# Attention of a last mixer: two-operation scaling, a new order of a query tile's steps, the last tile woven into the output projection

## The diff under test

The scaling on GpSimd (L2582) gets a second operation, a product with 1.0. The steps of a tile change places: the first turn of a tile comes after the next unit's swap, the second turn and the values come later, the split of a tile's result one unit later, and the second half's exponential and divide fall into the next unit. The values go to bank 3 and no longer to bank 6. GpSimd's product with the cosine waits for the projection's unit and not for the swap, and writes to a buffer of its own. What is left of the attention after 88 ticks is handed to `mix_out`, where TensorE takes 2 ticks after every second slice of the first two units and all the rest after slice 6 of 0 to 7, and ScalarE and VectorE run the rest ahead of their own work; `mix_out` then takes its accumulators from two banks and not from four.

```diff
--- before.py
+++ after.py
@@ -2319,6 +2319,10 @@
         self.clock[name] += 1
         return more
 
+    def finish(self, name, eng):
+        while self.advance(name, eng):
+            pass
+
     def tick(self, eng, n=1):
         name = [e for e in self.programs if self.engines[e] is eng][0]
         for _ in range(n):
@@ -2340,6 +2344,7 @@
     sink_of = [h for g in range(2) for j in range(4) for h in (8 * g + j, 8 * g + 4 + j)]
     place = lambda i: c.a(place_c(8 + i if i < 2 else i - 2), NL)
     tmp = lambda i: c.a(o["T"] + (i % 2) * NL, NL)
+    own_part = lambda i: c.a(SPARE + (i % 2) * NL, NL)
     s = lambda a, lo=0, n=NK: c.a(o["S"] + (a % 4) * NK + lo, n)
     pt = lambda a, lo=0, n=NK: c.a(o["PT"] + (a % 2) * NK + lo, n)
     partner = c.MS[:, 0:P]
@@ -2392,14 +2397,13 @@
             for t in range(4):
                 mm = pe.transpose(c.bank(3, P, t * P), c.a(o["VT"] + i * NL + t * P, P), c.ID[:])
             mm.then_inc(*v_turned.up())
-        for t in range(10):
+        for t in range(9):
             begin = 33 + 8 * t
             yield from steps.until("pe", begin)
             if t < 8:
                 swap(pe, 2 + t)
-            if 1 <= t <= 8:
-                yield from steps.until("pe", begin + 1)
-                turn(pe, 2 * t - 1)
+            if t:
+                turn(pe, 2 * t - 2)
             if t < 8:
                 yield from steps.until("pe", begin + 2)
                 own(pe, (2, 3), masked.at(2 * t + 1))
@@ -2411,9 +2415,11 @@
                         mm = pe.matmul(c.bank(2 + 2 * r + j // 2, 256, (j % 2) * 256), c.a(o["Q"] + t * NL + j * P, P, *q),
                                        c.a(o["K"] + (t // 4) * (NL + P) + j * P, 2 * WIN, *q), start=True, stop=True)
                 mm.then_inc(*scores.up())
-            if 1 <= t <= 8:
-                yield from steps.until("pe", begin + 3)
-                own(pe, (6,), low.at(t))
+            if t:
+                yield from steps.until("pe", begin + 4)
+                turn(pe, 2 * t - 1)
+                yield from steps.until("pe", begin + (6 if t < 7 else 4))
+                own(pe, (3,), low.at(t))
                 pe.wait_ge(*pt_a.at(2 * t))
                 pe.wait_ge(*pt_v.at(2 * t))
                 if t == 1:
@@ -2423,12 +2429,9 @@
                     for z in range(2):
                         for r in range(2):
                             kv = 2 * ((t - 1) // 4) + r
-                            mm = pe.matmul(c.bank(6, P, j * P, 64 * r, 64 * r + 64), c.a(o["V"] + (j + z) * 256 + kv * 64, 64),
+                            mm = pe.matmul(c.bank(3, P, j * P, 64 * r, 64 * r + 64), c.a(o["V"] + (j + z) * 256 + kv * 64, 64),
                                            pt(r, (2 * j + z) * P, P), start=(z == 0), stop=(z == 1))
                 mm.then_inc(*values.up())
-            if t < 8:
-                yield from steps.until("pe", begin + 7)
-                turn(pe, 2 * t)
 
     def exp(act, a):
         act.wait_ge(*neg.at(a + 1))
@@ -2449,31 +2452,27 @@
         act.activation(cos, s(0, NL, NL), ACT.Sin).then_inc(*wave.up())
         for t in range(10):
             begin = 33 + 8 * t
+            yield from steps.until("act", begin)
+            if t >= 2:
+                act.wait_ge(*values.at(t - 1))
+                act.activation(xh[:, (t - 2) * NL:(t - 1) * NL], c.bank(3), ACT.Copy).then_inc(*high.up())
             if 1 <= t <= 8:
-                yield from steps.until("act", begin + 1)
+                exp(act, 2 * t - 1)
+                copy_a(act, 2 * t - 2)
+                yield from steps.until("act", begin + 3)
                 copy_a(act, 2 * t - 1)
             if t < 8:
                 yield from steps.until("act", begin + 4)
                 exp(act, 2 * t)
-            if 1 <= t <= 8:
-                act.wait_ge(*values.at(t))
-                act.activation(xh[:, (t - 1) * NL:t * NL], c.bank(6), ACT.Copy).then_inc(*high.up())
-            if t < 8:
-                yield from steps.until("act", begin + 5)
-                exp(act, 2 * t + 1)
-                yield from steps.until("act", begin + 7)
-                copy_a(act, 2 * t)
 
     def rope(dve, i):
         dve.wait_ge(*swapped.at(i + 1))
         if i == 0:
             dve.wait_ge(*tables.at(1))
-        if i >= 2:
-            dve.wait_ge(*roped.at(i - 1))
         dve.tensor_tensor(tmp(i), c.bank(2), sin, ALU.mult).then_inc(*sined.up())
         dve.wait_ge(*sined.at(i + 1))
         dve.wait_ge(*cosined.at(i + 1))
-        dve.tensor_tensor(place(i), place(i), tmp(i), ALU.add).then_inc(*roped.up())
+        dve.tensor_tensor(place(i), own_part(i), tmp(i), ALU.add).then_inc(*roped.up())
 
     def mask(dve, a):
         dve.wait_ge(*scores.at(a // 2 + 1))
@@ -2538,25 +2537,23 @@
             yield from steps.until("dve", begin)
             if t < 8:
                 rope(dve, 2 + t)
+            if t >= 2:
+                dve.wait_ge(*high.at(t - 1))
+                q = slice((t - 2) * NL, (t - 1) * NL)
+                dve.tensor_tensor(xl[:, q], c.bank(3), xh[:, q].bitcast(F32), ALU.subtract).then_inc(*low.up())
             if 1 <= t <= 8:
-                yield from steps.until("dve", begin + 1)
-                copy_v(dve, 2 * t - 1)
+                copy_v(dve, 2 * t - 2)
+                divide(dve, 2 * t - 1)
             if t < 8:
                 yield from steps.until("dve", begin + 3)
                 mask(dve, 2 * t)
+            if 1 <= t <= 8:
+                copy_v(dve, 2 * t - 1)
+            if t < 8:
                 yield from steps.until("dve", begin + 4)
                 mask(dve, 2 * t + 1)
-            if 1 <= t <= 8:
-                dve.wait_ge(*high.at(t))
-                q = slice((t - 1) * NL, t * NL)
-                dve.tensor_tensor(xl[:, q], c.bank(6), xh[:, q].bitcast(F32), ALU.subtract).then_inc(*low.up())
-            if t < 8:
-                yield from steps.until("dve", begin + 5)
+                yield from steps.until("dve", begin + 6)
                 divide(dve, 2 * t)
-                yield from steps.until("dve", begin + 6)
-                divide(dve, 2 * t + 1)
-                yield from steps.until("dve", begin + 7)
-                copy_v(dve, 2 * t)
 
     steps = Steps(c, pe=pe_chain, act=act_chain, dve=dve_chain)
     block = c.stage()
@@ -2570,35 +2567,25 @@
 
     @block.gpsimd
     def _(pool):
-        for t in range(-2, 8):
+        for t in range(-2, 9):
             i = t + 2
-            pool.wait_ge(*swapped.at(i + 1))
-            if i == 0:
-                pool.wait_ge(*wave.at(2))
-            pool.tensor_tensor(place(i), place(i), cos, ALU.mult).then_inc(*cosined.up())
-            for a in (2 * t, 2 * t + 1) if t >= 0 else ():
+            if i < 10:
+                pool.wait_ge(*put.at(i + 1 if i < 2 else i + 3))
+                if i == 0:
+                    pool.wait_ge(*wave.at(2))
+                if i >= 2:
+                    pool.wait_ge(*roped.at(i - 1))
+                pool.tensor_tensor(own_part(i), place(i), cos, ALU.mult).then_inc(*cosined.up())
+            for a in (2 * t - 1, 2 * t):
+                if not 0 <= a < 16:
+                    continue
                 pool.wait_ge(*rec.at(a + 1))
                 for j in range(4):
-                    ins = pool.tensor_scalar(s(a, j * 256, 256), s(a, j * 256, 256), col(REC, a, j, 1), None, ALU.mult)
+                    ins = pool.tensor_scalar(s(a, j * 256, 256), s(a, j * 256, 256), col(REC, a, j, 1), 1.0, ALU.mult, ALU.mult)
                 ins.then_inc(*normed.up())
 
     linear(c, args, xp, KT, 12, NL, ready, lambda j: put.at(j + 1), scalar, tick=steps.tick, slots=2)
-
-    @block.tensor
-    def _(pe):
-        while steps.advance("pe", pe):
-            pass
-
-    @block.scalar
-    def _(act):
-        while steps.advance("act", act):
-            pass
-
-    @block.vector
-    def _(dve):
-        while steps.advance("dve", dve):
-            pass
-    return lambda k: low.at(k + 1)
+    return lambda k: low.at(k + 1), steps
 
 
 FFN2_EMB = 2 * KT * NL * 2 + 4 * NL + 2 * D + 2 * NL
@@ -2615,8 +2602,8 @@
         with c.room(A3["END"]) as c.high:
             c.border = 0
             ready = normalize(c, squares, lambda k, q: c.vec("gain10", k), xp)
-            done = chain_c(c, args, xp, ready, xh, xl)
-            squares = mix_out(c, args, (xh, xl, NL), done, y, "b_o")
+            done, steps = chain_c(c, args, xp, ready, xh, xl)
+            squares = mix_out(c, args, (xh, xl, NL), done, y, "b_o", steps)
     c.high = None
     return squares, y
 
@@ -2746,7 +2733,7 @@
     return scaled.at(KT)
 
 
-def mix_out(c, args, xp, ready, dst, bias=None):
+def mix_out(c, args, xp, ready, dst, bias=None, steps=None):
 
     squares = Squares(c, KT, NL, D)
     done = c.mark("act", KT)
@@ -2764,7 +2751,25 @@
     def vector2(dve, j):
         if j >= 2:
             squares.add(dve, j - 1)
```

(20 more changed lines are left out.)

## What the kernel has to compute

```python
def mixer_c(hn, pos, w_qkv, b_qkv, sinks, w_o, b_o):
    proj = (hn @ w_qkv + b_qkv).astype(F32)
    q = rope(proj[..., :C_Q].reshape(b, s, C_HEADS, C_HD), pos)
    k = rope(proj[..., C_Q:C_Q + C_KV].reshape(b, s, C_KV_HEADS, C_HD), pos)
    v = proj[..., C_Q + C_KV:].reshape(b, s, C_KV_HEADS, C_HD)
...
    def block(args):
...
        sc = jnp.einsum('btkgd,bskd->bkgts', qj, kj) * scale
        sc = jnp.where(valid, sc, -jnp.inf)
        m = jnp.maximum(jnp.max(sc, -1), sink)
        pr = jnp.exp(sc - m[..., None])
        den = jnp.sum(pr, -1) + jnp.exp(sink - m)
        pr = pr / den[..., None]
        return jnp.einsum('bkgts,bskd->btkgd', pr, vj)
...
    return o.astype(hn.dtype) @ w_o + b_o
```

## The kernel as it stood

| what | before |
|---|---|
| TensorE products busy, of the span | 3229.4 us, 93% |
| VectorE / ScalarE / GpSimd busy | 45% / 34% / 6% |
| 2850 to 2930 us: TensorE busy in each 20 us | 15.03, 15.03, 15.01, 16.07 us |
| the same, granted TensorE clock | 0.84 |
| granted clock by 1 us, 2884 to 2887 / 2888 to 2894 us | 1.00 / 0.50 |
| 2960 to 2970 / 2970 to 2980 us: TensorE busy | 2.98 / 9.12 us |
| the same, granted clock | 0.50 / 0.67 |
| one mask (L2485) / its maximum (L2487) | 1222 / 1220 ns |
| one exponential of 128x256 (L2437), 4 to a half tile | 493 ns |
| copy of a turned half, VectorE (L2502) / ScalarE (L2444) | 690 / 597 ns |

### Profiler output for the unedited kernel

How to read it: one execution, slowest core, us unless ns; L and a number is a source line. 1 busy time by engine, 2 the same in 40 slices (tenths; PEclk the granted TensorE clock), 3 DMA queues, 4 the chain that set the end, 5 groups by cost and what they waited for, 6 DMA issues and landing times.

```text
span 3468.8 us, 42192 instructions
## 1 busy us (share of the span) xinstructions
PE 3229.4 (93%) x17354; PEld 2542.6 (73%) x17354; DVE 1550.0 (45%) x2331; ACT 1167.3 (34%) x1892; POOL 193.2 (6%) x222
## 2 busy tenths in 40 slices
PE   7898899999999899999998899999999887899998
PEld 5655587887888656778887677878888665688886
DVE  2145535434445345464555453254444455354444
ACT  3134433313223234343334532233223333332232
POOL 0012200000000012100000010000000024100000
PEclk9899999999999899999998899899999888899998
DMA  6500013333112200122222101122222110122221
GB/s 242 211 18 1 1 49 143 112 117 139 61 61 90 82 10 1 49 85 97 97 91 72 53 32 43 37 79 103 93 96 97 59 49 25 67 98 92 97 97 55
DMA packets 74030, 269.26 MB, mean 78 GB/s; under 512 B 9064, under 2 KB 9832, under 8 KB 72560
## 3 DMA queue, kind: packets, MB, share of 16 engines
q1 hardware_dynamic: 73840, 266.57, 21.8%
HBM read 264.44 MB, written 2.10 MB: 77 GB/s over the span
## 4 chain that ended last, share of the span: by engine, by line
PE 83%; DVE 8%; ACT 3%; issue 3%; DMA 2%; POOL 1%; SPq 0%; POOLq 0%; ACTq 0%; DVEq 0%
PE PS L393 62%; PE PS L1285 2%; PE PS L1262 2%; PE PS L1188 2%; PE PS L480 2%; DVE room L1468 1%; PE PS L1272 1%; POOL room L2582 1%; PE PS L585 1%; PE PS L1242 1%; DMA RING<-in_stream 1%; PE PS L640 1%; DMA room<-in_w_ada 1%; PE PS L2905 1%; DVE H L2799 1%
## 5 line engine op out<-in xcount | busy, mean ns | idle before, releaser
L393 PE MATMUL PS<-room,WHI 128*128 128x512 f32 (+1 forms) x7200 | 2049.6, 381 | 54.9 <-DVE room L715 13.8
L393 PEld LDWEIGHTS PS<-room,WHI 128*128 128x128 f32 x7200 | 1275.7, 191 | 353.6 <-issue 98.8
L393 PE MATMUL PS<-room,WLO 128*128 128x512 f32 (+1 forms) x3600 | 1245.7, 376 | 0.0
L393 PEld LDWEIGHTS PS<-room,WLO 128*128 128x128 f32 x3600 | 640.5, 191 | 128.8
L349 DVE TENSOR_TENSOR WLO<-RING,WHI 128x1024 fp32r<-128x1024 f32 x371 | 453.6, 1223 | 383.9 <-ACT WHI L340 382.9
L340 ACT ACTIVATE WHI<-RING 128x1024 fp32r<-128x1024 f32 x371 | 390.1, 1054 | 545.7 <-PE PS L393 534.4
L831 DVE SCALAR_TENSOR_TENSOR H<-PS,VEC,H 128x511 f32<-128x511 f32 (+1 forms) x132 | 83.1, 657 | 307.4 <-ACT H L809 307.4
L809 ACT ACTIVATE H<-PS,VEC 128x512 f32<-128x512 f32 (+1 forms) x132 | 88.4, 703 | 349.0 <-PE PS L393 349.0
L1262 PE MATMUL PS<-room 96*128 96x256 f32 (+1 forms) x432 | 154.3, 476 | 11.2 <-ACT SQ L1373 7.7
L774 DVE SCALAR_TENSOR_TENSOR X<-PS,MOD,X 128x512 f32<-128x512 f32 x96 | 60.5, 658 | 221.4 <-PE PS L393 221.3
L1468 DVE TENSOR_REDUCE room<-PS 128x1 f32<-128x768 f32 (+1 forms) x120 | 101.8, 849 | 100.8 <-PE PS L1262 100.3
(11 more groups left out here) (354 smaller groups left out, 2706.8 us busy)
## 6 DMA issues: line engine op xcount, KB each, us to landing
RING<-in_stream SPq DMA_DIRECT2D x370, 512.0 KB, 3.5
room<-in_w_ada SPq DMA_DIRECT2D x84, 512.0 KB, 5.7
H<-in_w_ada SPq DMA_DIRECT2D x12, 512.0 KB, 4.7
room<-in_consts SPq DMA_DIRECT2D x4, 1024.0 KB, 9.6
room<-in_wq SPq DMA_DIRECT2D x2, 1728.0 KB, 7.4
X<-in_x_in SPq DMA_DIRECT2D x2, 1536.0 KB, 10.6
room<-in_wple SPq DMA_DIRECT2D x2, 1024.0 KB, 4.9
out_dram<-H SPq DMA_DIRECT2D x8, 256.0 KB, 2.0
```

The source lines that it names most:

```text
L393: mm = pe.matmul(acc, wt[:, w], xt[:, k * xw + lo:k * xw + lo + q], start=(k == 0 and z == 0), stop=(k == kt - 1 and z == 2))
```

## A guess before measuring

TensorE was taken as the engine everything waits for, idle in the last mixer's attention behind GpSimd's scaling. Seven shorter intervals (40 us) plus the woven end (14 us) save 54 us, giving 3426 us, range 3409 to 3445.

## On the chip

Faster: a run takes 1.4% less time than it did.

The changed kernel takes 3425.75 us, the median of 4 runs (3413.74 to 3431.05); the kernel before took 3478.56 us beside it (4 runs, 3474.73 to 3481.04). The ratio is 0.9855, with a 95% interval from 0.9839 to 0.9871. The profiled execution took 3431.05 us, with a span of 3428.9 us.

A forecast was written before the change was run, and what follows sets the result against it.

The forecast's parts named there:

- gain of 54 us: Whole change: 40 us from seven tile intervals plus 14 us at the end of the last mixer's attention; faster 0.95.
- A tile's interval falls from 20.2 to 13.5 to 14.5 us: Last mixer's attention: idle stretch and half clock go, leaving TensorE's work at full clock, VectorE's 10.9 us close under it.
- The first half's scaling was to end 8.6 us behind the scores: Attention tile: mask, exponential, second mask, copy, divide and scaling end near 8.6 us; TensorE reaches the turn near 8.3 us.
- Four scalings fall from 3.7 to about 1.9 us: GpSimd's scaling ahead of a tile's first turn: 922 ns each becomes 477 ns, the two-operation form's shortest time elsewhere.
- The half clock behind the wait: TensorE behind the 4.97 us wait before a tile's turn: granted clock 0.50 for about 6 us, which should go.
- Seven intervals save 40 us: Scores 0 to 7 of the attention, about 138 us apart, shrink to seven intervals of 14 us.
- At the end 14 us are saved: Last scores to output projection, 20.4 us exposed: weaving leaves about 18 us, with 42 of the pair's 48 products done.
- two waits of some 3 us: Last tile, woven into the output projection: about 18 us behind its scores, with two waits of some 3 us each.
- Two accumulator banks in place of four cost nothing: Output projection: no loss from fewer banks, as a unit lasts 5.3 us and its eviction 0.7.
- The strongest way to the other side: Attention tiles coupled by the late divide and shared bank 3: interval 22 us, not 14; about 3482 us; slower 0.03.

## Review

### Why the prediction was right, and where its sum was not

The prediction was 3426 us (3409 to 3445), and the time 3425.75 us. The direction and the range were right, and the mechanism in the main; that the middle was met so closely is in part luck, as its gain of 54 us was about 10 us too large, and the first comparison had about 8 us of variation from elsewhere in it.

**The main cause.** In the attention of the last mixer two chains of waits return on themselves once a tile. In the kernel before, one is 20.19 us long and ends last: scores, mask, exponential, divide, GpSimd's scaling of the first half (4.70 us), the turn on TensorE, the swap and six products of the projection, a second turn, the next scores. In the chain of the kernel before, at one tile:

```profile
2884.09 4.70 POOL room L2582 x4
...
2888.83 1.97 PE PS L2381 x8
...
2895.79 1.95 PE PS L2411 x16
```

The other is only 1.0 us shorter and stays on GpSimd: its scaling of both halves (8.3 us), the product with the cosine for the next tile, the rotary sum, the next scores. The change shortens the scaling in both (one operation takes 478 ns in place of 922), and its new order leaves four scalings ahead of the cosine product in place of eight and lets TensorE work while the rest goes on. The stretch from the first eviction of the attention's projection to the last of the output projection fell from 229.9 us to 203.2 us with the new scaling alone, to 215.4 with the new order alone, to 193.7 with both, and with the weaving on top to 185.7 and, in a second trace, 184.5 us. So of some 44 us, 36 come from the faster scaling and the new order together, the scaling being the larger part by the traces, and 8 from the weaving. TensorE's idle time from the first scores to the eighth fell from 35.3 to 10.4 us. Which part of the new order does it (the turn's later place, or the cosine product's earlier wait and own buffer) was not separated.

The interval in the table is the time from one tile's scores to the next tile's, in the middle tiles. Each stretch is from one trace; the changed kernel's two differ by 1.2 us.

| kernel | interval, us | stretch, us | time against before, ratio |
|---|---|---|---|
| before | 20.2 | 229.9 | 1 |
| before, wait filled with idle products | 19.2 | 224.6 | 0.9996 |
| order alone | 16.1 to 17.7 | 215.4 | 0.9941 |
| order and weaving | 15.9 to 16.6 | 206.1 | 0.9929 |
| scaling alone | 15.6 to 16.5 | 203.2 | 0.9937 |
| scaling and order | 14.0 | 193.7 | 0.9906 |
| all of the change | 14.0 | 185.7, 184.5 | 0.9855, 0.9876 |

- *A tile's interval falls from 20.2 to 13.5 to 14.5 us, set by TensorE's work.* The size was right, 14.03 us; the reason was not quite. TensorE works 12.7 us of the 14.03, all at full clock, and still waits 1.12 us for the scaling ahead of the first turn, so the chain of mask, exponential, divide, scaling and turn still sets the pace. The first half's scaling was to end 8.6 us behind the scores and ended 9.3 us behind them (2869.12 to 2878.40 us). Four operations took 2.88 and not 1.9 us there, which more than accounts for the difference. Without the 1.12 us the interval would be about 12.9 us, an estimate from these figures.
- *Four scalings fall from 3.7 to about 1.9 us, by the shortest time of the two-operation form elsewhere.* The price of the new form was right: a group that nothing disturbs takes 1.84 us. The group that TensorE waited for was mis-sized at both ends: 4.70 us before and 2.88 after.
- *The half clock behind the wait is a loss of its own, and its going is a gain.* Half right. The granted clock did rise, from 0.84 to 0.97 over this stretch, and TensorE's work shrank by 9.4 us. But with the wait filled by 20 idle products on TensorE, and so the clock at 1.00 in the middle tiles, the kernel before gained only 1.0 us a tile, and its time didn't move (ratio 0.9996, from 0.9978 to 1.0014). The chain over GpSimd was 19.17 us long, right under the 20.19. The prediction read the chain over the turn, which did end last, and not the second one behind it, with the cosine product queued on GpSimd behind both halves' scaling; in that one a slow scaling counts eight times in each tile and not four. The run with the new scaling alone bears it out: the eight took 3.6 us less, which puts this chain at 15.6 us, and a middle tile of that kernel with the clock at 1.00 had an interval of 15.57 us. The Trainium skill, "TensorE: Matmul & The Clock Gate", section "What's actually happening", says that the array's clock follows how busy the engine was; the trace agrees (0.50 behind a wait of 4.97 us, 1.00 with that wait filled).
- *Seven intervals save 40 us.* The term was mis-sized: from the first scores to the eighth it was 136.0 us before (138 taken) and 101.7 after (98 taken), so 34.3 us. After the change the first two intervals were 15.2 and 14.8 us, and the last 15.5, as it holds 24 products of the output projection.
- *At the end 14 us are saved.* Mis-sized too: from the end of the last scores to the first eviction of the output projection it took 31.5 us before and 21.6 after, so 9.9 us. The projection's first pair of units ran in 11.0 us before; a saving of 14 us with six of its 48 products left needs one of about 13. And the last tile needed 20.6 us behind its scores in place of 18: TensorE waited five times, 7.6 us in all, where two waits of some 3 us were expected. With the weaving alone undone the stretch was 8.0 us longer.
- *Two accumulator banks in place of four cost nothing.* Nearly: evictions of the single units follow each other in 5.49 us before and after, and from the first eviction to the eighth it took 33.65 us before and 34.02 after.
- *The strongest way to the other side, an interval of 22 us by the divide behind two masks and by the shared bank.* It did not come: behind the two masks TensorE's wait ahead of the first turn came to 1.12 us, and the scores waited 0.23 us and for no bank.

### What to carry to other kernels

Where work goes round once a tile, look for everything that one engine does in program order inside the circle, not only for the operation that the visible wait names: here a product for the next tile stood behind eight scalings. Filling a wait with idle products is a cheap test of what an engine's idleness and clock really cost; here it was 1 us of 20, since a second chain was only that much shorter. Measure a change of 1% by the stretch that it touches as well as by the whole time: here the stretch gave 44 us in two traces, and the whole time 53 and 44, while what lies outside it varied by 11 us over eight traces.

### What the runs showed that was not expected

- GpSimd's scaling of 128x256 takes 922 ns with one operation and 478 ns with two, the second a product with 1.0, on the same operands in the same place.
- A GpSimd scaling that meets VectorE's split of the weights (two inputs in SBUF, 1.23 us) is drawn out by about 1 us: 1525 ns at most in place of 478, and four in 2.88 us (2875.52 to 2878.40 us, the split from 2876.00 to 2877.23 us) against 1.84 us for four that meet no such operation. The kernel before has it too, with 1999 ns at most in place of 922, and four in 4.70 us. It is why the faster scaling alone took 2.86 and not 1.8 us from the wait before the turn: there the first half's four scalings end before the split starts and take 1.85 us. Moving the split alone was not tried. The Trainium skill, "GPSIMD Engine Reference", section "Specifications", says that GpSimd's SBUF interfaces are shared with VectorE, with contention from its instructions with two SBUF inputs; the trace agrees, with the 1.04 us just given.
- The two gains overlap: the scaling alone gave 26.7 us and the order alone 14.5, which is 41.2, and both together 36.2.
